# Down projection of a macaron encoder layer with its matmuls on two row tiles of TensorE

**Trace summary.** How to read it: one execution, slowest core, us unless ns; L and a number is a source line. 1 busy time by engine, 2 the same in 40 slices (tenths; PEclk the granted TensorE clock), 3 DMA queues, 4 the chain that set the end, 5 groups by cost and what they waited for, 6 DMA issues and landing times.

```text
span 1588.0 us, 21547 instructions
## 1 busy us (share of the span) xinstructions
PE 1561.9 (98%) x7368; PEld 1293.0 (81%) x7368; DVE 1028.5 (65%) x1763; ACT 683.2 (43%) x1406; POOL 58.7 (4%) x51
## 2 busy tenths in 40 slices
PE   6999999999999999999999999999999999999998
PEld 5888888888888888888777788888888888888886
DVE  7965555655468755863557678765555555497666
ACT  7533333333244444633566555433333333344454
POOL 0000000000000000040222100000000000000000
PEclk9999999999999999999999999999999999999999
DMA  5333322222386433543312522332333332864343
GB/s 176 113 129 123 106 99 99 99 99 99 132 323 206 114 93 100 133 93 80 67 54 67 172 80 82 120 111 99 110 115 114 110 106 79 296 241 139 94 133 120
DMA packets 157733, 195.58 MB, mean 123 GB/s; under 512 B 43616, under 2 KB 96992, under 8 KB 157664
## 3 DMA queue, kind: packets, MB, share of 16 engines
q1 hardware_dynamic: 157520, 194.42, 37.7%
q10 hardware_dynamic: 144, 0.26, 0.0%
HBM read 145.89 MB, written 48.76 MB: 123 GB/s over the span
## 4 chain that ended last, share of the span: by engine, by line
PE 88%; DVE 5%; ACT 4%; issue 1%; DMA 1%; SPq 0%; DVEq 0%; ACTq 0%
PE bank L615 87%; ACT probs L1240 2%; DVE w L1376 1%; DMA stage_u<-in_ffn_w_up 1%; ACT w L931 1%; ACT probs_T L1252 1%; PE bank L645 1%; DVE soft L1834 0%; DVE raw L1520 0%; PE bank L764 0%; DVE hT L1855 0%; DVE x_res L1867 0%; DVE hn L1404 0%; DVE buf L1537 0%; DVE slot L1529 0%
## 5 line engine op out<-in xcount | busy, mean ns | idle before, releaser
L615 PE MATMUL bank<-forms,slot 128*128 128x512 f32 x3744 | 851.8, 389 | 1.5 <-DVE forms L1441 0.8
L615 PEld LDWEIGHTS bank<-forms,slot 128*128 128x128 f32 x3744 | 702.1, 188 | 147.6 <-DVE slot L1529 1.4
L615 PE MATMUL bank<-b_ring,a_ring 128*128 128x512 f32 x1848 | 420.6, 389 | 0.0
L615 PEld LDWEIGHTS bank<-b_ring,a_ring 128*128 128x128 f32 x1848 | 346.6, 188 | 72.0 <-DVE b_ring L1572 0.4
L1031 ACT ACTIVATE buf<-bank 128x512 f32<-128x512 f32 x120 | 71.5, 598 | 333.6 <-PE bank L615 332.4
L1537 DVE TENSOR_TENSOR buf<-buf,bank 128x512 f32<-128x512 f32 x120 | 82.2, 686 | 181.6 <-PE bank L615 94.3
L1049 ACT ACTIVATE a_ring<-a_raw 128x512 fp32r<-128x512 f32 x154 | 97.0, 630 | 210.8 <-DMA a_raw<-hidden_forms 210.7
L1569 DVE TENSOR_TENSOR a_ring<-a_raw,a_ring 128x512 fp32r<-128x512 f32 x154 | 106.2, 690 | 109.0 <-ACT a_ring L1049 109.0
L615 PE MATMUL bank<-w,hT 128*128 128x512 f32 (+1 forms) x576 | 115.8, 358 | 0.2 <-DVE w L1376 0.2
L615 PE MATMUL bank<-hT,w 128*128 128x512 f32 x480 | 113.9, 394 | 1.1 <-DVE w L1376 1.1
L615 PEld LDWEIGHTS bank<-w,hT 128*128 128x128 f32 x576 | 93.9, 189 | 15.8 <-DVE w L1376 0.6
(11 more groups left out here) (120 smaller groups left out, 1076.4 us busy)
## 6 DMA issues: line engine op xcount, KB each, us to landing
a_raw<-hidden_forms SPq DMA_DIRECT2D x154, 256.0 KB, 2.7
hidden_forms<-buf SPq DMA_DIRECT2D x148, 256.0 KB, 2.1
stage_g<-in_ffn_w_gate SPq DMA_DIRECT2D x22, 1024.0 KB, 5.3
stage_u<-in_ffn_w_up SPq DMA_DIRECT2D x22, 1024.0 KB, 7.8
down_w<-in_ffn_w_down SPq DMA_DIRECT2D x16, 1024.0 KB, 9.4
x_res<-in_x SPq DMA_DIRECT2D x16, 512.0 KB, 8.6
stage_qkv<-in_attn_w_qkv SPq DMA_DIRECT2D x32, 256.0 KB, 3.7
stage_o<-in_attn_w_o SPq DMA_DIRECT2D x64, 128.0 KB, 2.9
```

Source lines behind the costliest of these rows:

```text
L615: mm = pe.matmul(psum, lhs, rhs, start=(first and n == 0 and v == 0), stop=(last and n == len(parts) - 1 and v == 2), skip_group_check=True)
```

**Old kernel.**

| what | value |
|---|---|
| time, median of 3 runs | 1589.34 us (1588.88 to 1589.61) |
| the profiled execution: its time, its span | 1589.86 us, 1588.0 us |
| TensorE matmul busy (PE) | 1561.9 us, 98% of the span, 7368 instructions |
| TensorE weight load busy (PEld) | 1293.0 us, 81%, 7368 instructions |
| VectorE busy (DVE) | 1028.5 us, 65% |
| ScalarE busy (ACT) | 683.2 us, 43% |
| mean granted TensorE clock | 0.999 of full speed |

**Computes.**

```python
D_MODEL, SEQ, D_FF = 1024, 1024, 2816

def swiglu(h, w_gate, w_up, w_down):
    return (jax.nn.silu(h @ w_gate) * (h @ w_up)) @ w_down

def reference(x, ...):
    x = x + 0.5 * swiglu(rmsnorm(x, ffn1_norm), ffn1_w_gate, ffn1_w_up, ffn1_w_down)
    x = x + sink_window_attention(rmsnorm(x, mix_norm), ...)
    x = x + 0.5 * swiglu(rmsnorm(x, ffn2_norm), ffn2_w_gate, ffn2_w_up, ffn2_w_down)
    return rmsnorm(x, final_norm)
```

**Modification.** Each step of the down product is cut into matmuls of 64 contracted rows. Two tiles of tokens go side by side: the upper 64 rows for one tile and the lower 64 rows for the next, in turn, for the three parts; later the halves are swapped, so that each tile gets its other 64 rows. The first turn is done for tiles 0 and 1, then for tiles 2 and 3, and then the second turn in the same order. A new semaphore, `row_done`, is waited for before a bank that one half has written is written by the other half. The wait for `down_free` now covers all four banks of a product at once. The last product of the second block keeps the old form.

```diff
--- before.py
+++ after.py
@@ -288,6 +288,7 @@
         down_step = sem("down_step")
         down_full = sem("down_full")
         down_free = sem("down_free")
+        row_done = sem("row_done")
 
 
         proj_hi = sem("proj_hi")
@@ -729,6 +730,44 @@
                 elif j == 3 and (n < LAST_PRODUCT or not q):
                     mm.then_inc(down_step, 1)
 
+            rows_done = [0]
+
+            def down_rows(q, n, j, turn):
+
+                p, g = divmod(n, GROUPS)
+                r = split_place(q, n)[0]
+                for v, (a, b) in enumerate(((0, 0), (0, 1), (1, 0))):
+                    for t in (j, j + 1):
+                        k = 64 * (turn if t == j else 1 - turn)
+                        mm = pe.matmul(banks[4 * (1 - p % 2) + t][:, :], a_ring[r][k:k + 64, a, t * P:(t + 1) * P],
+                                       b_ring[r][k:k + 64, b, :],
+                                       start=g == 0 and p in (0, 1, 3) and turn == 0 and v == 0,
+                                       stop=g == GROUPS - 1 and p in (1, 5, 6) and turn == 1 and v == 2,
+                                       skip_group_check=True)
+                        if v == 2 and turn == 1 and g == GROUPS - 1:
+                            mm.then_inc(down_full, 1)
+                if turn == 0 or (j == 0 and g < GROUPS - 1):
+                    mm.then_inc(row_done, 1)
+                    rows_done[0] += 1
+                elif g < GROUPS - 1:
+                    mm.then_inc(down_step, 1)
+
+            def down_product(q, n):
+
+                p, g = divmod(n, GROUPS)
+                if g == 0 and p >= 2:
+                    pe.wait_ge(down_free, 28 * q + 4 * (p - 1))
+                if g > 0:
+                    pe.wait_ge(row_done, rows_done[0])
+                down_rows(q, n, 0, 0)
+                if g > 0:
+                    pe.wait_ge(down_step, (STEPS - PRODUCTS) * q + (GROUPS - 1) * p + g)
+                down_rows(q, n, 2, 0)
+                pe.wait_ge(row_done, rows_done[0] - 1)
+                down_rows(q, n, 0, 1)
+                pe.wait_ge(row_done, rows_done[0] - (1 if g < GROUPS - 1 else 0))
+                down_rows(q, n, 2, 1)
+
             def down(q, between):
                 for n in range(STEPS if between else LAST_PRODUCT):
                     if n == GROUPS:
@@ -736,8 +775,7 @@
                         pe.wait_ge(hidden_done, 4 * GROUPS * (q + 1))
                         pe.wait_ge(block_summed, 6 * (GROUPS - 1) * (q + 1))
                     pe.wait_ge(down_ready, 2 * STEPS * q + 2 * (n + 1))
-                    for j in range(4):
-                        down_tile(q, n, j)
+                    down_product(q, n)
                     if between and n in TURN_AFTER:
                         between(TURN_AFTER.index(n))
                 for j in range(0 if between else 4):
```

**Predicted.** The prediction took TensorE, through the pace of its matmuls, to bound the kernel where the change acts. It summed 1589.3 us + 9 us for swaps of halves + 1 us for waits and tiling changes = 1599 us, range 1564 to 1622 us.

**Outcome.** Change in run time: +0.15%.

The kernel with row pairs takes 1591.24 us (median of 20 runs, 1591.02 to 1592.11) against 1589.07 us for the kernel before on the same chip. The ratio is 1.0015 with a 95% interval of 1.0009 to 1.0021. So it is about 2.2 us slower: a real difference, but a small one for a change that rewrites 1716 of the 1848 down matmuls.

The account below looks back on a forecast made before the run.

Parts of the forecast that it names:

- the forecast of 10 us: Whole kernel: added time expected over 1589.3 us, 9 us for swapping halves plus 1 us for waits and changes of tiling.
- the case to which I gave the smallest chance: Whole kernel: time within 0.2% of the kernel before, chance 0.18.
- a term that measured nothing: Down products: idle of the other half when each turn swaps halves, 19 us at most, 9 us taken.
- TensorE bounds the down product: Where the change acts: TensorE holds 88% of the chain of waits and is busy for all of 203 us.
- a pair costs what a full matmul costs: Down matmuls: two halves run beside each other but take 228 ns a pair, so no gain from streaming.
- Two swaps of the halves: 143 down products: each swap idles the other half up to 65 ns; 19 us at most, 9 us taken.
- The new waits for the preceding six matmuls: Down pairs: waits mostly hide, as three pairs take 0.68 us against 389 ns to a matmul's end.
- 1 us for waits and changes of tiling together: Down products: 1 us added for waits on the preceding six matmuls and for changes of tiling.
- The way to the other side: Down matmuls: two half tiles hide 16 ns of weight loading each, giving back 27 us, about 1562 us; faster 0.30.

**Why the prediction was right or wrong.**

The main cause of the measured outcome: a pair of 64-row matmuls holds TensorE exactly as long as the one 128-row matmul that it replaces, 227.7 against 227.6 ns, so 1716 pairs for 1716 matmuls win nothing. The experiment shows it most plainly: with one matmul of every pair left out the kernel still took 1591.68 us, with both it took 1591.24 us. Row tiles fill rows that would be idle, and a matmul of 128 rows leaves none idle. The 2.2 us that it is slower come mainly from changing between pairs and full-row matmuls and back: alternating them step by step brought the time to 1624.27 us, 0.49 us for each change in and out, and going back to full rows only around the four groups of transposes at the end of the first block took it from 1591.24 to 1590.26 us, beside 1589.32 us for the kernel before.

I predicted 1599 us, 1564 to 1622 us, with slower by over 0.2% at 0.52, and within 0.2% at 0.18. It became 1591.24 us, 0.15% slower. The direction was right and the range held it, but the forecast of 10 us was more than four times the 2.2 us measured, and the outcome fell into the case to which I gave the smallest chance. Nine of the ten us rested on a term that measured nothing, so that the direction came out right is in good part luck. Point by point:

- TensorE bounds the down product, at the full granted clock. Right: after the change too, it is busy for all of the 203 us between 460 and 663 us, at a clock of 1.00.
- The halves run side by side, and a pair costs what a full matmul costs, 228 ns; this was read off the matmuls of the attention scores, which come in such pairs. Right: 227.7 ns. The two numbers compared there, 129 ns for a pair and 130 ns for a transpose, were averages; by the starts it is 112 and 109 ns, which says nearly the same.
- Two swaps of the halves in each of 143 steps ("products" in the prediction), each with an idle of up to 65 ns, 19 us at most and half of that, 9 us, in the sum: this step failed. I took the 65 ns that a score matmul costs on average for the time between the two starts of a pair. An average of 65 ns says that two fit into 129 ns, not that they start 65 ns apart. In the changed kernel they start 3.3 ns apart, and across a swap pairs start 226.7 ns apart as elsewhere. By the same formula, 143 x 2 x 3.3 ns are below 1 us, and the trace shows none of it. The trace of the kernel before already held a warning: of its 120 pairs of score matmuls 96 start 6 or 7 ns apart, and only 24 start 54 or 55 ns apart. The Trainium skill, in "TensorE: Matmul & The Clock Gate", section "Measured speedup vs the span model", puts this distance at about 4 ns for each further tile; the trace of the changed kernel agrees, with 3.3 ns.
- The new waits for the preceding six matmuls would mostly hide. Right: pairs with a wait in front and pairs without one start 226.7 ns apart.
- 1 us for waits and changes of tiling together. Right in kind, too small: the first block alone pays 1.57 us around the transposes, of which 0.18 us are a wait for a bank, and the long stretches of the two blocks pay 0.24 and 0.15 us. The Trainium skill, in "TensorEngine Tiling (Array Packing)", section "Key Properties", says that changing the tiling mode drains TensorE. The trace agrees in so far as the first weight load after a change starts some 315 ns after the matmul ahead of it instead of 3 ns; a change in and out came to 0.49 us between matmuls of 512 columns.
- The way to the other side: a full matmul takes some 15 ns (16 in the prediction) beyond the 212 ns in which its 512 columns stream, at 106 ns for 256 columns; these would come from loading weights into rows in use and be hidden by two half tiles, giving 1562 us. It did not come. The 15 ns are there at 64 rows as at 128, with the other half working or idle. They did not shrink when half as many columns of weights were loaded (1594.94 us), though that run changed the form of the matmul as well; and in the kernel before each load is over some 36 ns before its own matmul starts. What the 15 ns are is not shown.

Had the term for the swaps been 0 and that for the waits and changes of tiling 2 us, the same sum would have given 1591.3 us.

**What to carry to other kernels.**

Row tiles pay when a matmul contracts over fewer rows than the engine has; splitting a matmul that already fills 128 rows into two of 64 rows only doubles the instructions, since each half takes the full time (227.8 ns alone, 227.6 ns for the full matmul). If pairs are used, keep them in one long run: each change between pairs and full rows, in and out, cost 0.5 us here between matmuls of 512 columns and 0.31 to 0.36 us around a group of eight transposes, while semaphore waits placed three pairs behind what they wait for cost nothing. Read the distance between starts from starts, and do not take an average cost per instruction for it.

**What the runs showed that I had not expected.**

- A change of tiling disturbs more than its own moment. With pairs and full rows alternating step by step, a step took 2.97 us instead of 2.72: 0.2 us of that lie in the first two matmuls, whose weight loads no longer run beside the matmul ahead, and 0.05 us in a spacing that ran between 221 and 236 ns instead of a steady 226.7 to the end of the step.
- Loading 64 instead of 128 columns of weights, which leaves out half of each output, made the kernel before slower, by 5.6 us: 230.8 instead of 227.6 ns per matmul, although each load took 134 instead of 188 ns. No run here explains it.
- 1716 matmuls of half the rows, placed beside 1716 others, cost no time at all: 1591.24 us with them, 1591.68 us without.
